# Recurrence scan: the inverse turned by 64x64 products on the four corners of TensorE

### What does this kernel compute?

```python
def rwkv7_scan(r, w, k, v, kk, b, s0):
    def step(s, inp):
        r_t, w_t, k_t, v_t, kk_t, b_t = inp
        sa = jnp.einsum('bhvk,bhk->bhv', s, kk_t)
        s = s * w_t[:, :, None, :] - sa[..., None] * b_t[:, :, None, :] + v_t[..., None] * k_t[:, :, None, :]
        return s, jnp.einsum('bhvk,bhk->bhv', s, r_t)
    ...
for d in range(2):
    ...
    y_c, s_c = rwkv7_scan(*rwkv_dir_inputs(prep_c, d), s0)
    y_l, _ = rwkv7_scan(*rwkv_dir_inputs(prep_l, d), s_c)
```

### What does the change do?

The turn is no longer two 128x128 transposes into bank 4 with a signal of their own, but eight 64x64 products with the identity, one for each pair, direction and head, into columns 256 to 383 of the banks that the half product of the same half writes. ScalarE's copy of the turned inverse waits for the same signal as the copy of the half product, and TensorE's waits that guarded bank 4 go. At level 1 TensorE waits for the couplings before the turn rather than after it, and VectorE makes the couplings before the first update.

```diff
--- before.py
+++ after.py
@@ -1293,7 +1293,6 @@
     prepared, exps_ready = signal("chunk_prepared"), signal("decays_ready")
     grams_ready, x_filled = signal("grams_ready"), signal("inverse_filled")
     x_ready, nt_ready, xt_last = signal("inverse_ready"), signal("couplings_ready"), signal("turned_inverse_last")
-    turned, xt_ready = signal("inverse_turned"), signal("turned_inverse_ready")
     p_done, p_ready, dx_done = signal("half_product_done"), signal("half_product_ready"), signal("step_done")
     scores_done, scores_read, tok_done = signal("scores_done"), signal("scores_read"), signal("tokens_done")
     tok_read = signal("tokens_read")
@@ -1372,13 +1371,9 @@
                                        (kdT, bT)[which][d][h, j, chunk_at(d, i)], ident64[h], start=True, stop=True)
             ins.then_inc(tok_done.sem, 1)
 
-        def turn(s, first=False):
-            pe.wait_ge(x_ready)
-            if not first:
-                pe.wait_ge(xt_ready)
-            for j in (2 * s, 2 * s + 1):
-                ins = M.transpose(psum[4][:, P * j:P * j + P], X[:, j, :, :].rearrange("p h t -> p (h t)"), ident)
-            ins.then_inc(turned.sem, 1)
+        def turn(s):
+            quads(lambda j, d, h: psum[2 * s + d][HALF[h], 256 + 64 * (j % 2):320 + 64 * (j % 2)],
+                  lambda j, d, h: X[HALF[d], j, h, :], lambda j, d, h: ident64[HALF[d]], s)
 
         def half_product(s):
             quads(lambda j, d, h: psum[2 * s + d][HALF[h], 64 * (j % 2):64 * (j % 2) + 64],
@@ -1444,9 +1439,10 @@
             ins.then_inc(out_done.sem, 1)
 
         def forward(i, s, lv):
-            turn(s, first=i == 0 and lv == 1 and s == 0)
+            pe.wait_ge(x_ready)
             if lv == 1:
                 pe.wait_ge(nt_ready)
+            turn(s)
             half_product(s)
 
         for i in range(NCH):
@@ -1508,12 +1503,11 @@
                 S.activation(PM[:, d], g, ACT.Exp, scale=RDECAY).then_inc(exps_ready.sem, 1)
 
         def keep_turned(i, s):
-            act.wait_ge(turned)
-            S.activation(XT[i % 2][:, 2 * s:2 * s + 2], psum[4][:, 256 * s:256 * s + 256]
-                         .rearrange("p (j d t) -> p j d t", j=2, d=2), ACT.Identity).then_inc(xt_ready.sem, 1)
+            act.wait_ge(p_done)
+            S.activation(XT[i % 2][:, 2 * s:2 * s + 2].rearrange("p j d t -> p d j t"),
+                         pair(s, 256, P).rearrange("p d (j t) -> p d j t", j=2), ACT.Identity)
 
         def keep_half(s):
-            act.wait_ge(p_done)
             S.activation(PS[:, s].rearrange("p d j t -> p d (j t)"), pair(s, 0, P), ACT.Identity)\
                 .then_inc(p_ready.sem, 1)
 
@@ -1610,8 +1604,8 @@
         def first_update(s):
             dve.wait_ge(x_filled)
             dve.wait_ge(grams_ready)
+            couplings(s)
             update(s, 0)
-            couplings(s)
 
         def next_update(s, lv):
             dve.wait_ge(dx_done)
```

### What did one profiled run look like?

How to read it: one execution, slowest core, us unless ns; L and a number is a source line. 1 busy time by engine, 2 the same in 40 slices (tenths; PEclk the granted TensorE clock), 3 DMA queues, 4 the chain that set the end, 5 groups by cost and what they waited for, 6 DMA issues and landing times. The chain is left out here.

```text
span 3208.3 us, 67261 instructions
## 1 busy us (share of the span) xinstructions
PE 2978.0 (93%) x29242; PEld 2453.6 (76%) x29242; DVE 1894.7 (59%) x3111; ACT 1158.9 (36%) x2206; POOL 361.0 (11%) x264
## 2 busy tenths in 40 slices
PE   6999799979999999999979999989988999988998
PEld 3778488868888887787767787878777787877777
DVE  3134655567555552284477988357767655776854
ACT  4111444433211131134554433226354424545342
POOL 1322000003343400153001000010000000000000
PEclk9999899989999999999999999989999999998999
DMA  8661000011212121212001332322101232210222
GB/s 315 260 230 53 2 4 4 4 74 47 63 62 65 59 66 60 66 58 66 1 1 57 101 98 85 103 82 79 60 4 41 83 95 68 73 41 4 73 86 79
DMA packets 62753, 230.18 MB, mean 72 GB/s; under 512 B 7456, under 2 KB 7968, under 8 KB 62240
## 3 DMA queue, kind: packets, MB, share of 16 engines
q1 hardware_dynamic: 62496, 226.36, 21.5%
HBM read 224.24 MB, written 2.10 MB: 71 GB/s over the span
## 5 line engine op out<-in xcount | busy, mean ns | idle before, releaser
L2769 DVE SCALAR_TENSOR_TENSOR x_all<-arena,vec,x_all 128x512 f32<-128x512 f32 x240 | 180.0, 750 | 10.4 <-ACT arena L2891 3.3
L372 PE MATMUL bank<-h_high_ffn,w_high_ffn 128*128 128x256 f32 (+1 forms) x656 | 169.3, 340 | 7.0 <-ACT arena L1989 7.0
L372 PE MATMUL bank<-h_low,w_high_ffn 128*128 128x256 f32 (+1 forms) x656 | 168.8, 338 | 0.0
L372 PE MATMUL bank<-h_high_ffn,ring_low 128*128 128x256 f32 (+1 forms) x656 | 167.4, 336 | 0.0
L2039 DVE SCALAR_TENSOR_TENSOR bank<-arena,vec,bank 128x512 f32<-128x512 f32 (+1 forms) x220 | 150.2, 701 | 25.5 <-DVE bank L2037 0.3
L2156 DVE SCALAR_TENSOR_TENSOR arena<-arena,vec 128x512 f32<-128x512 f32 x176 | 132.3, 752 | 19.5 <-ACT arena L2116 14.0
L2103 DVE TENSOR_TENSOR ring_low<-ring,w_high_b 128x1024 fp32r<-128x1024 f32 x72 | 87.9, 1223 | 92.8 <-ACT w_high_b L2098 92.4
L372 PE MATMUL bank<-h_high_b,w_high_b 128*128 128x512 f32 x320 | 131.1, 410 | 10.3 <-DVE h_low L3535 5.2
L372 PE MATMUL bank<-h_high_d,w_high_d 128*128 128x512 f32 x336 | 136.2, 405 | 4.3 <-ACT arena L2896 4.3
L372 PEld LDWEIGHTS bank<-h_high_ffn,w_high_ffn 128*128 128x128 f32 x656 | 123.4, 188 | 20.6 <-issue 7.3
L372 PEld LDWEIGHTS bank<-h_low,w_high_ffn 128*128 128x128 f32 x656 | 125.3, 191 | 13.7
(11 more groups left out here) (631 smaller groups left out, 7931.5 us busy)
## 6 DMA issues: line engine op xcount, KB each, us to landing
arena<-in_ada_w_dram SPq DMA_DIRECT2D x96, 512.0 KB, 6.1
ring<-in_ffn_up_dram SPq DMA_DIRECT2D x88, 512.0 KB, 3.6
ring<-in_d_branch_dram SPq DMA_DIRECT2D x56, 512.0 KB, 3.6
ring<-in_ffn_down_dram SPq DMA_DIRECT2D x48, 512.0 KB, 3.5
ring<-in_d_in_dram SPq DMA_DIRECT2D x32, 512.0 KB, 3.6
ring<-in_ab_in_dram SPq DMA_DIRECT2D x19, 512.0 KB, 7.1
ring<-in_c_in_dram SPq DMA_DIRECT2D x17, 512.0 KB, 3.6
ring<-in_d_join_dram SPq DMA_DIRECT2D x16, 512.0 KB, 3.5
```

The costliest lines, as they stand in the source:

```text
L372: ins = M.matmul(bank_of(tile % 2 if pair is None else pair, seg), w[:, at], x(k, seg), start=first, stop=last)
L2769: ins = V.scalar_tensor_tensor(y, halves2(cpad[i][:, tap:tap + LAT]), w, y, ALU.mult, ALU.add)
```

### How long did it take before?

| | before |
|---|---|
| time, median of 3 runs | 3211.16 us (3209.25 to 3211.87) |
| span of the profiled execution | 3208.3 us |
| TensorE matmul busy | 2978.0 us (93%) |
| TensorE weight load busy | 2453.6 us (76%) |
| VectorE busy | 1894.7 us (59%) |
| ScalarE busy | 1158.9 us (36%) |
| the scan, 373 to 667 us | 294.0 us: TensorE 284.35, VectorE 146.56, ScalarE 136.24 us busy, granted clock 0.99 |

### What did the forecast say?

The prediction took TensorE's queue to bound the scan: per chunk 7 x 0.24 + 2 x 0.15 - 0.2 = 1.8 us saved, about 21.5 us for 12 chunks, giving 3190 us, range 3181 to 3200 us.

### What happened to the run time?

New time over old: 1.0102, so slower.

The kernel became slower: 3243.60 us (median of 4 runs, 3241.55 to 3244.78) beside 3210.32 us for the kernel before (3209.25 to 3211.87). The ratio is 1.0102, 95% interval 1.0091 to 1.0114. The forecast was 3190 us.

A forecast was written before the change was run, and what follows sets the result against it.

The forecast's parts named there:

- the array's queue sets the time: In the scan TensorE's queue runs almost without a hole, so a cheaper turn saves about 0.24 us where products follow without a wait.
- the eight corner products cost only their 0.23 us on the array: In each turn, eight corner products, sixteen records, take 0.23 us where the old turn holds TensorE's queue about 0.47 us.
- the later copies do no harm: ScalarE's second copy ends 1.5 us after the turn's start instead of 1.27; no new wait, at most a few short ones.
- The strongest case to the contrary: Scan steps wait for the second copy, 60 x 0.25 = 15 us with nothing saved: 3226 us; slower by over 0.2%, chance 0.04.
- the change of order at the first level costs 0.2 us a chunk: In a chunk's first slot the turn, formerly beside VectorE's couplings, begins after them: a loss of about 0.2 us.
- the clock plays no part: The granted clock is near full in the scan, so nothing was expected from it.

### Why was the prediction wrong?

**That the array's queue sets the time, read as time per product: half right.** The forecast took 0.47 us for an old turn and 0.23 us for a new one from the spacing of products, and got 1.8 us a chunk, 21.5 us in all. In two kernels that served for timing only, every product of the scan outside the inverse was issued once for two pairs of heads, with 128 moving columns in place of twice 64. That halves the records of these products and leaves their moving columns and all waits as they were. Between these two the same change made the kernel 18.2 us faster (3189.85 us against 3208.07 us). So the sign and about the size hold for a TensorE that has its instructions in time; the 18.2 us is the worth in those kernels, not exactly that in the unaltered one.

**That the eight corner products cost only their 0.23 us on the array: the step that failed.** An old turn is two pairs of records; a new one is sixteen. The sum had no term for getting them to the engine. That supply of instructions is the cause of the loss, which came to 33.3 us (3243.60 us against 3210.32 us) in place of a gain of 21.5 us. In the kernel before with a burst of 1024 pairs of corner products put ahead of the scan, none of which waits for anything, TensorE runs 128 pairs in about 1.9 us and then stands for 1.2 to 1.7 us, over and over: 3.645 us for 128 pairs. The instruction queue's packets are 16384 bytes, which is 256 instructions or 128 pairs, and one packet comes in each such period. The 11455 pairs of the changed scan need 11455 / 128 x 3.645 = 326 us by that rate, and the scan took 331 us. The 9772 pairs of the old one need 278 us, and it took 301.6 us, set by the array and its waits. So the change moved the scan from one limit to the other: 54 us of idle time without a releaser against 26 us before, 28 us more in a scan 29.4 us longer. The same kernel with a turn of four one-record transposes in place of the sixteen record pairs, all else unchanged, took 3207.96 us beside 3211.85 us for the kernel before: the loss comes with the added records, and not with the waits or the order. (Fewer records alone do not make a turn cheap: one of eight record pairs, products over 128 rows with 128 moving columns, took 3240.30 us without holes 128 pairs apart, because it holds the array's queue 0.68 us.)

The Trainium skill, page "Advanced Engine Details and Errata", section "ISA Cache", says that instructions are cached in lines of 16 KB, 256 instructions, and that there are only two; it also gives 128 KB for TensorE, which would be eight such lines. The trace agrees in the size of the line: packets of 16384 bytes and holes 128 pairs apart. Of a reserve it shows no more than the two lines: the burst met its first hole after 159 pairs, 318 instructions or 20 KB, though TensorE had been idle for 1.99 us just before. The section gives no rate; the 3.645 us is from the run with the burst.

**That the later copies do no harm: right.** The second copy was forecast to end 1.5 us after the turn's start; it ended 1.42 us after it, and no wait of TensorE for either copy shows in the scan. With the late copies and the new order kept and the turn made of four one-record transposes, the kernel was 3.9 us faster than the one before. That turn is 0.10 us cheaper on the array than the old one, some 10 us in all, so the late copies, the order and short holes left over can have cost a few microseconds together, and not the 33.3 us. The strongest case to the contrary that the forecast named, steps that wait for the copy, 3226 us, did not happen. The slower outcome came by another way.

**That the change of order at the first level costs 0.2 us a chunk: right in sign, about half in size.** It was not run alone, but the kernel with the four one-record transposes has that order and hardly any holes. In it the gap ahead of the second half's first turn is about 0.25 us in ten of the eleven chunks after the first, where the kernel before has 0.15 us: 0.10 us a chunk. The gap ahead of the first half's first turn is 0.15 us in both, with one exception.

**That the clock plays no part: right.** 0.99 in the scan in both kernels.

What misled was the queue without holes in the old trace. At 31 ns a pair it looked like one that would run faster as soon as the products were made cheaper, and nothing in that trace shows how near the other limit was. By the rate measured afterwards it had headroom of 8% in instructions (278 of 301.6 us), and the change spent 17% more of them.

### What carries over to other kernels?

Where TensorE runs many small products, count records as well as time: two limits stand side by side, the array's spacing (here about 15 ns a pair on four corners, 29 ns on two) and the supply (28.5 ns a pair on average). A product on four corners runs at its own rate only in short bursts, so splitting two wide instructions into eight narrow ones is worth it only if the stage as a whole stays under the supply. The sign in a trace is idle time marked "issue" in the middle of a loop without waits, at distances of 128 weight loads. The remedy that worked here is fewer records: one-record transposes in place of two-record products took back all of the loss (3207.96 us), and wider moving operands elsewhere in the scan took back 4.9 us of it with the corner turns kept (3238.67 us). A shorter array time took back nothing.

### What did the runs show of the hardware?

- Instruction supply of TensorE: 3.47 or 3.73 us for 128 pairs of records, mean 3.645 us, in an undisturbed burst, with 256 instructions in a 16384-byte packet. The packets themselves were under way for 1.05 us on average in the changed scan; in the burst each began 1.1 to 1.3 us after TensorE had resumed and ended 1.2 to 1.6 us before it resumed again. What fills these two stretches stays open.
- Four transposes of 64 rows and all columns, one record each, held the queue for less time than two transposes of the full array: 0.27 us from their start to the next product against 0.37 us, and 0.42 us against 0.52 us from the last product before them (medians over the scan).
- Products with 128 rows, 64 columns of the array and 128 moving columns held the queue 0.68 us for four (eight records), the gap before them included, and cost 28.5 us over 120 turns although they had half of the corner turn's records.
